# Interleaving the four streams of a mixer loop: an even weave against an explicit list

## The chip, the cores and the metric

The kernel runs on all 8 cores of one Trainium2 chip. Each core takes one sequence of the batch. The time is the device time of the slowest core, in microseconds, as the median of repeated runs.

## The reference

One layer on x of 8 x 2048 x 1024, float32. A combined projection feeds a short gated convolution and a gated DeltaNet (4 heads of 128, chunks of 64 tokens); their outputs go through `w_out` and are added to x. A mixture of 32 experts follows (best group, then two experts in it), and a last norm.

```python
h = rms_norm(x, mix_norm_g); proj = h @ w_in
a_h, a_b, a_c, d_q, d_k, d_v, d_z, d_beta, d_alpha = jnp.split(proj, split_idx, axis=-1)
y_a = short_conv_mixer(a_h, a_b, a_c, conv_a_w, conv_a_norm_g)     # b * conv(c * h), group norm
# gated DeltaNet: q, k, v = silu(conv(...)), q and k normalised, chunks of 64:
uw = triangular_solve(eye + L, rhs)        # L from k k^T, beta and the decay
v_new = u_i - w_i @ state
o_i = qd_i @ state + a_i @ v_new
state = state * exp(gl_i) + kd_i^T @ v_new  # serial over the chunks
x = x + concat([y_a, rms_norm(o, norm_g) * silu(z)]) @ w_out
h = rms_norm(x, ffn_norm_g)
x = x + hier_moe(h, router_group_w, router_expert_w, w_gate, w_up, w_down)
out = rms_norm(x, final_norm_g)
```

## The kernel before

The mixers work on 8 blocks of 256 tokens, each in four streams. A is the projection with norm (X), gates (G1, G2), convolution mixer (H, C, B, S) and q, k, v, z (Q, Z, KN). B builds the chunk matrices of the DeltaNet: decay (bg, e0, e1), k k^T and q k^T (kk, qk), the inverse by repeated squaring (nt, n1 to n5, b1 to b4, r1 to r5) and w0, w1. C is the recurrence over four chunks (V0, K0 to V3, K3) with the output norm (E0, E1). D is the output projection (W), the second norm (N), the router's transposes and logits (T, L), the choice of experts (R) and the slots that are scattered to memory (RK). While block b is in B and C, block b+1 is in A and block b-1 in D. All five engines walk through one common list, `PLAN`, and do their own part of each step, with semaphores between them, so an engine never takes a later step before an earlier one. `weave` spreads the steps of A and D evenly over those of B and C. A, D and the E steps share four PSUM banks in the order of the list; B and C use the other four. GpSimd also issues 30 casting transfers of expert weights, one at every 15th step. The experts' stage follows when all blocks are through.

In the loop the list before reads, for one block (the number is the block relative to B's):

```
B0.bg B0.e0 A1.X B0.e1 A1.G1 B0.kk D-1.W00 B0.qk A1.H0 B0.nt D-1.W01 B0.n1 A1.C0 B0.b1 A1.G2 B0.kt0 D-1.W10
B0.r1 A1.B0 B0.n2 D-1.W11 B0.b2 A1.H1 B0.kt1 A1.S0 B0.r2 D-1.N0 B0.n3 A1.C1 B0.b3 D-1.N1 B0.vt0 A1.Q0 B0.r3
A1.B1 B0.n4 D-1.T00 B0.b4 A1.Q1 B0.vt1 D-1.T01 B0.r4 A1.S1 B0.n5 A1.Q2 B0.r5 D-1.L0 B0.w0 A1.Q3 B0.w1 D-1.T10
C0.V0 A1.Q4 C0.K0 A1.Q5 C0.V1 D-1.T11 C0.K1 A1.Z0 C0.V2 D-1.L1 C0.K2 A1.Z1 C0.V3 A1.KN0 C0.K3 D-1.R C0.E0
A1.KN1 C0.E1 D-1.RK
```

Of the kernel before, what the change touches and what calls it, by code (L numbers as in the profile page):

```python
# [14 lines left out]
D = 1024  # L15
# [9 lines left out]
NB = S // TB  # L25
# [25 lines left out]
A_ORDER = ["X", "G1", "H0", "C0", "G2", "B0", "H1", "S0", "C1", "Q0", "B1", "Q1", "S1", "Q2", "Q3", "Q4", "Q5", "Z0", "Z1", "KN0", "KN1"]  # L51
B_ORDER = ["bg", "e0", "e1", "kk", "qk", "nt", "n1", "b1", "kt0", "r1", "n2", "b2", "kt1", "r2", "n3", "b3", "vt0", "r3", "n4", "b4", "vt1", "r4", "n5", "r5", "w0", "w1"]
C_ORDER = ["V0", "K0", "V1", "K1", "V2", "K2", "V3", "K3", "E0", "E1"]
D_ORDER = ["W00", "W01", "W10", "W11", "N0", "N1", "T00", "T01", "L0", "T10", "T11", "L1", "R", "RK"]
# [27 lines left out]
EMPTIED = {"X": ("Aa", "LNX"), "G1": ("Aa", "BA"), "G2": ("Aa", "GC"), "KN0": ("Aa", "KL0"), "KN1": ("Aa", "KL1"), "Z0": ("Aa", "SZ0"), "Z1": ("Aa", "SZ1")}  # L82
# [12 lines left out]
EMPTIED["RK"] = ("Dd", "SL")  # L95


def weave(main, fill):

    out, j = [], 0  # L100
    for i, t in enumerate(main):
        out.append(t)
        while j < len(fill) and (j + 1) * len(main) <= (i + 1) * len(fill):
            out.append(fill[j])
            j += 1
    return out + fill[j:]


def block_plan():

    plan = [("A", 0, n) for n in A_ORDER]
    for i in range(NB):
        main = [("B", i, n) for n in B_ORDER] + [("C", i, n) for n in C_ORDER]
        fill = [("D", i - 1, n) for n in D_ORDER] if i else []
        nxt = [("A", i + 1, n) for n in A_ORDER] if i + 1 < NB else []
        plan += weave(main, weave(nxt, fill) if nxt else fill)
    return plan + [("D", NB - 1, n) for n in D_ORDER]


PLAN = block_plan()  # L120
SHARED = [t for t in PLAN if (t[0] in "AD" and t[2] in EMPTIED) or (t[0] == "C" and t[2] in ("E0", "E1"))]
USE = {t: k for k, t in enumerate(SHARED)}
SHARED_BANKS = (0, 1, 2, 7)


CAST_FROM = 24
CAST_EVERY = 15

PRE_EXPERTS = [n for n in range(NE) if n % 3 == 2]
CAST_EXPERTS = [n for n in range(NE) if n % 3 != 2]  # L130
# [29 lines left out]
def build():  # L160
# [23 lines left out]
    out = nc.dram_tensor("out", [S, D], F32, kind="ExternalOutput").ap()  # L184
# [51 lines left out]
    def emptied(tok):  # L236

        stream, name = EMPTIED[tok[2]]
        s, c = SEM[stream]
        return s, c.at(tok[1], name)  # L240
# [208 lines left out]
    def sp_program(e):  # L449
# [12 lines left out]
            e.dma_start(out=xt[:, t, :], in_=x_tok[t * 128:(t + 1) * 128, :]).then_inc(d_xt[t], 16)  # L462
        e.wait_ge(s_kp, 1)
        e.dma_start(out=Tv.rearrange("(p a c) o -> p a (c o)", a=2, c=TR // 8), in_=zt[:, None, :].to_broadcast([128, 2, TR // 8])).then_inc(d_z, 16)
        for st, b, n in PLAN:
            if st == "A" and n == "KN1" and b + 1 < NB:

                e.wait_ge(s_Ag, Ag.at(b, "KB1"))
                e.wait_ge(s_Aa, Aa.at(b, "KE1"))
                e.dma_start(out=xs, in_=x_blk[b + 1]).then_inc(d_x, 16)  # L470
            elif st == "D" and n == "N1":
                for t in range(2):
                    e.wait_ge(s_Dd, Dd.at(b, "X%d1" % t))
                    e.dma_start(out=x1d[(2 * b + t) * 128:(2 * b + t + 1) * 128, :], in_=xt[:, (2 * b + t) % 3, :]).then_inc(d_x1s[t], 16)
            elif st == "D" and n == "T01":
                for t in range(2):
                    e.wait_ge(s_Dd, Dd.at(b, "H%d" % t))
                    e.dma_start(out=H2[(2 * b + t) * 128:(2 * b + t + 1) * 128, :], in_=h2b[:, t, :]).then_inc(d_h2[t], 16)
            elif st == "D" and n in ("L0", "RK"):
                t = 0 if n == "L0" else 1  # L480
                k = 2 * b + t
                if k + 3 < NT:

                    e.wait_ge(d_x1s[t], 16 * (b + 1))
                    e.wait_ge(s_fill, USE[("D", b, "T%d1" % t)] + 1)
                    e.wait_ge(s_Dd, Dd.at(b, "H%d" % t))
                    e.wait_ge(s_Da, Da.at(b, "SS%d" % t))
                    e.dma_start(out=xt[:, k % 3, :], in_=x_tok[(k + 3) * 128:(k + 4) * 128, :]).then_inc(d_xt[k % 3], 16)
# [52 lines left out]
    def cast_weights(e, k):  # L541

        m, c = PRE_EXPERTS[k // 3], k % 3
        e.dma_start(out=Wb[m * 128:(m + 1) * 128, 4096 * c:4096 * c + 4096].rearrange("p (a c) -> p a c", a=2), in_=w_exp[m * 128:(m + 1) * 128, 4096 * c:4096 * c + 4096].rearrange("p (a c) -> p a c", a=2)).then_inc(d_pre[m], 16)


    def pool_program(e):
# [44 lines left out]
            v += 4  # L592
        e.wait_ge(s_kp, 34)

        ncast, nstep = 0, 0
        for st, b, n in PLAN:
            par = b % 2
            nstep += 1
            if nstep > CAST_FROM and (nstep - CAST_FROM) % CAST_EVERY == 0 and ncast < 3 * len(PRE_EXPERTS):

                cast_weights(e, ncast)
                ncast += 1
            if st == "A":
# [5 lines left out]
                elif n[0] == "Q":  # L609
                    i = int(n[1])  # L610
# [154 lines left out]
    def pe_program(e):  # L765
# [4 lines left out]
        def shared_bank(tok):  # L770
            k = USE[tok]
            if k >= 4:
                s, v = emptied(SHARED[k - 4])
                e.wait_ge(s, v)
# [2 lines left out]
        def b_bank(b, name):  # L777
            return 3 + (Bp.pos[name] - 1) % 4

        for st, b, n in PLAN:  # L780
            par = b % 2
            if st == "A":
                bk = shared_bank((st, b, n))
# [167 lines left out]
            elif st == "C":  # L951
                j = int(n[1])
# [4 lines left out]
            elif st == "D" and n in EMPTIED:  # L957
                bk = shared_bank((st, b, n))
                if n[0] == "W":
                    t, dh = int(n[1]), int(n[2])  # L960
# [7 lines left out]
                elif n[0] == "T":  # L968
                    t, hh = int(n[1]), int(n[2])
# [4 lines left out]
                elif n[0] == "L":  # L974
                    t = int(n[1])
# [168 lines left out]
    def act_program(e):  # L1144
        e.wait_ge(d_small, 16 * 10)
        e.activation(out=ab_s[:, 0, :], in_=ab_s[:, 0, :], func=AF.Exp).then_inc(s_kd, 1)
        e.wait_ge(s_kp, 34)
        for st, b, n in PLAN:
            par = b % 2
            if st == "A":  # L1150
                k = USE[(st, b, n)]
# [70 lines left out]
                elif n[0] == "Q":  # L1222
                    i = int(n[1])
# [92 lines left out]
            elif st == "C":  # L1316
                j = int(n[1])
# [9 lines left out]
            elif st == "D":  # L1327
                if n in ("W01", "W11"):
                    t = int(n[1])
# [5 lines left out]
                elif n in ("N0", "N1"):  # L1335
                    t = int(n[1])
# [6 lines left out]
                elif n[0] == "T":  # L1343
                    t, hh = int(n[1]), int(n[2])
# [101 lines left out]
    def dve_program(e):  # L1446
# [35 lines left out]
                        e.wait_ge(s_Ad, Ad.at(b, "MS%s%d" % ("ab"[j], u)))  # L1482
                    e.scalar_tensor_tensor(out=ycv[:, u, j, :], in0=prod[:, 2 * u + j, tap:tap + TB], scalar=caw_s[:, 2 * u + j, tap:tap + 1], in1=ycv[:, u, j, :], op0=ALU.mult, op1=ALU.add).then_inc(s_Ad, 1)

        for st, b, n in PLAN:
            par = b % 2
            if st == "A":
                k = USE[(st, b, n)]
# [104 lines left out]
            elif st == "C" and n[0] == "E":  # L1593
                j = int(n[1])
# [6 lines left out]
            elif st == "D":  # L1601
# [3 lines left out]
                if n[0] == "W":  # L1605
                    t, dh = int(n[1]), int(n[2])
# [3 lines left out]
                elif n in ("N0", "N1"):  # L1610
                    t = int(n[1])
                    e.wait_ge(s_Da, Da.at(b, "RR%d" % t))
                    e.scalar_tensor_tensor(out=h2b[:, t, :], in0=xt[:, (2 * b + t) % 3, :], scalar=r2[:, t:t + 1], in1=g2bc[:], op0=ALU.mult, op1=ALU.mult).then_inc(s_Dd, 1)
                elif n[0] == "T":
                    t, hh = int(n[1]), int(n[2])
                    e.wait_ge(s_Da, Da.at(b, "HI%d%d" % (t, hh)))
                    e.tensor_tensor(out=f2(xlo[:, 4 * hh:4 * hh + 4, :]), in0=ps(bk), in1=f2(xhi[:, 4 * hh:4 * hh + 4, :]), op=ALU.subtract).then_inc(s_Dd, 1)
                elif n[0] == "L":
                    t = int(n[1])
# [193 lines left out]
    with nc.Block() as block:  # L1813
        block.sync(sp_program)
        block.scalar(act_program)
        block.vector(dve_program)
        block.gpsimd(pool_program)
        block.tensor(pe_program)
# [42 lines left out]
```

## Time and profile before

| | before |
|---|---|
| median of 3 runs | 1709.38 us (1709.04 to 1723.06) |
| profiled execution | 1711.18 us, span of its slowest core 1709.6 us |
| spans of the cores | 1686.8 to 1709.6 us |
| TensorE (PE) busy | 1154.0 us, 68% |
| VectorE (DVE) busy | 775.3 us, 45% |
| ScalarE (ACT) busy | 767.7 us, 45% |
| GpSimd (POOL) busy | 460.0 us, 27% |
| chain that ended last | PE 38%, DMA 16%, issue 15%, DVE 14%, ACT 13% |

The chain that ended last is followed back from the last instruction, each step to what released it; "issue" is time in which an engine waited for nothing that the profile shows. The profile's clock is the share of full speed that TensorE was granted. The loop lasts to about 930 us, its last D steps to about 962 us.

### The profile page before, as it was taken

To read this page: it belongs to the slowest core of one execution; us is meant where nothing else is said; L and a number is where in the kernel's file an instruction comes from. 1 tells how busy PE (TensorE), PEld (TensorE's weight loads), DVE (VectorE), ACT (ScalarE), POOL (GpSimd) and SP (SyncE) were. 2 spreads that over 40 slices of the span, in tenths; PEclk is the share of its full clock that TensorE was granted. 3 is DMA by queue.
4 is the path that set the end of the run, shared out by engine and by line. 5 is a ranking of instruction groups with operands and counts; after the bars stand their busy time and mean duration, and the time that the engine had idled before them with its cause. 6 is when DMAs were issued, how large, how long until landed. Compare 5 with 4: busy or idle time off the path is not lost.

```text
span 1709.6 us, 30656 instructions; the slowest of 8 cores (1686.8 to 1709.6 us)
## 1 busy us (share of the span) xinstructions
PE 1154.0 (68%) x10383; PEld 765.3 (45%) x10383; DVE 775.3 (45%) x1518; ACT 767.7 (45%) x1256; POOL 460.0 (27%) x599
## 2 busy tenths in 40 slices
PE   0758585684874857838656182778978888888836
PEld 0536263362552634616433161456655655565612
DVE  0636364472663644736544630334433344344418
ACT  0445355354452543534523130455544565455727
POOL 4121201212103021021121442433544443354200
PEclk9968596786976967859765596899999999999968
DMA  9703243232334423324380329789988988998289
GB/s 168 139 28 68 54 100 87 60 90 61 88 63 87 100 62 73 77 62 108 66 149 23 113 49 203 148 190 215 178 181 190 212 160 201 207 176 180 51 285 312
DMA packets 58615, 216.51 MB, mean 127 GB/s; under 512 B 19856, under 2 KB 20304, under 8 KB 41312
## 3 DMA queue, kind: packets, MB, share of 16 engines
q0 software_dynamic: 34960, 127.01, 41.7%
q1 hardware_dynamic: 23504, 87.53, 15.2%
q8 instruction: 89, 1.46, 0.3%
q14 instruction: 62, 0.51, 0.1%
HBM read 495.72 MB, written 73.16 MB: 333 GB/s over the span
## 4 chain that ended last, share of the span: by engine, by line
PE 38%; DMA 16%; issue 15%; DVE 14%; ACT 13%; POOL 2%; DVEq 1%; SPq 1%; ACTq 0%; POOLq 0%
DMA xw<-w_exp,widx 11%; PE psum L814 7%; PE psum L1066 5%; PE psum L1048 5%; PE psum L967 4%; PE psum L1030 3%; DVE hT L1493 3%; PE psum L1037 2%; DMA ab_s<-dtb 2%; PE psum L1084 2%; ACT xw L1382 2%; DMA w<-Ys_scr 2%; DVE St L1591 1%; DVE acc L1474 1%; PE psum L830 1%
## 5 line engine op out<-in xcount | busy, mean ns | idle before, releaser
L814 PE MATMUL psum<-hT,win 128*128 128x256 bf16 x1792 | 245.4, 298 | 0.0
L1382 ACT CAST xw<-xw 128x2048 bf16<-128x2048 f32 x90 | 167.9, 1898 | 111.4 <-DMA xw<-w_exp,widx 110.9
L814 PEld LDWEIGHTS psum<-hT,win 128*128 128x128 bf16 x1792 | 182.5, 106 | 36.8
L1066 PE MATMUL psum<-xw,xoT 128*128 128x512 bf16 x480 | 123.8, 417 | 76.4 <-ACT xw L1382 76.4
L1755 DVE CAST xw<-xw 128x2048 bf16<-128x2048 f32 x90 | 107.7, 1224 | 92.8 <-DMA xw<-w_exp,widx 92.8
L1048 PE MATMUL psum<-w,hmid 128*96 128x512 bf16 x512 | 118.0, 384 | 7.8 <-DVE hmid L1762 6.3
L1474 DVE SCALAR_TENSOR_TENSOR acc<-raw,dcw_s,acc 128x256 f32<-128x256 f32 x288 | 117.5, 476 | 3.0 <-ACT acc L1236 2.8
L1066 PEld LDWEIGHTS psum<-xw,xoT 128*128 128x128 bf16 x480 | 49.4, 105 | 140.3 <-issue 99.5
L1037 PE MATMUL psum<-xbT,w 128*128 128x192 bf16 x1024 | 91.8, 249 | 7.1 <-DMA w<-w_exp 5.5
L1030 PE MATMUL psum<-xbT,w 128*128 128x192 bf16 x1024 | 93.4, 252 | 3.5 <-issue 3.5
L1030 PEld LDWEIGHTS psum<-xbT,w 128*128 128x128 bf16 x1024 | 88.7, 100 | 12.4 <-issue 5.9
L1084 PE MATMUL psum<-xw,hmT 128*128 128x512 bf16 x240 | 63.0, 410 | 43.9 <-DVE hmT L1787 21.9
L713 POOL DMA_INDIRECT xw<-w_exp,widx x30 | 30.8, 1025 | 229.4 <-ACT osil L1411 107.1
L1037 PEld LDWEIGHTS psum<-xbT,w 128*128 128x128 bf16 x1024 | 86.5, 99 | 7.8 <-issue 7.6
L1048 PEld LDWEIGHTS psum<-w,hmid 128*96 128x96 bf16 x512 | 61.3, 125 | 51.5 <-issue 10.8
L720 POOL DMA_INDIRECT Ys_scr<-Yo,sidx x64 | 63.7, 995 | 65.7 <-DVE hmT L1787 30.4
L1745 DVE CAST Yo<-psum 96x512 bf16<-96x512 f32 x64 | 44.0, 687 | 73.7 <-PE psum L1048 55.8
L621 POOL COPY halo<-raw 128x6 f32<-128x6 f32 x48 | 14.5, 303 | 218.3 <-ACT raw L1232 212.8
L1762 DVE TENSOR_TENSOR hmid<-sil,psum 128x768 bf16<-128x768 f32 x32 | 30.5, 954 | 91.9 <-PE psum L1037 46.3
L1493 DVE SCALAR_TENSOR_TENSOR hT<-acc,g_s,rbc 128x256 bf16<-128x256 f32 x64 | 45.5, 780 | 54.9 <-ACT rbc L1164 54.9
L698 POOL DMA_INDIRECT xb<-H_scr,gidx x64 | 63.4, 991 | 23.7 <-issue 14.3
L830 PE MATMUL psum<-GU,bd_f 128*128 128x512 f32 x16 | 16.4, 1127 | 77.3 <-POOL GU L635 77.3
(324 smaller groups left out, 2265.1 us busy)
## 6 DMA issues: line engine op xcount, KB each, us to landing
w<-w_exp POOLq DMA_DIRECT2D x66, 1024.0 KB
Wb_scr<-w_exp POOLq DMA_DIRECT2D x30, 1024.0 KB, 8.9
w<-Wb_scr SPq DMA_DIRECT2D x30, 1024.0 KB
acc<-x_blk SPq DMA_DIRECT2D x8, 1024.0 KB, 6.5
xt<-x_tok SPq DMA_DIRECT2D x16, 512.0 KB, 8.1
x_scr<-xt SPq DMA_DIRECT2D x16, 512.0 KB, 3.9
xw<-x_scr SPq DMA_DIRECT2D x16, 512.0 KB
w<-Ys_scr SPq DMA_DIRECT2D x32, 256.0 KB, 8.2
```

What stands on the lines that cost most here:

```text
L720: e.indirect_dma_start(out=Ys, out_offset=bass.IndirectOffsetOnAxis(ap=sidx[0:RP, 32 * r + n:32 * r + n + 1], axis=0), in_=Yo[:, n % NYO, ...
L814: mm = e.matmul(ps(bk, TB, TB * j), lhsT=win[:, i0 + j, kc, :], rhs=hT[:, kc, :], start=(kc == 0), stop=(kc == 7))
L967: mm = e.matmul(ps(bk), lhsT=src, rhs=wout[:, kc, dh * 512:(dh + 1) * 512], start=(kc == 0), stop=(kc == 7))
L1030: mm = e.matmul(ps(fc // 2, CAP, (fc % 2) * CAP), lhsT=wgt[s][0][:, kc, fc * 128:(fc + 1) * 128], rhs=xbT[:, par, kc, :], start=(kc == 0), ...
L1037: mm = e.matmul(ps(2 + fc // 2, CAP, (fc % 2) * CAP), lhsT=wgt[s][1][:, kc, fc * 128:(fc + 1) * 128], rhs=xbT[:, par, kc, :], start=(kc == ...
L1048: mm = e.matmul(ps(bk, 512, 0, 0, RP), lhsT=hmid[:, par, fc, r * RP:(r + 1) * RP], rhs=wgt[s][2][:, fc, dh * 512:(dh + 1) * 512], start=(f ...
L1066: mm = e.matmul(ps(bk), lhsT=xoT[:, kc, :], rhs=w[:, kc, :], start=(kc == 0), stop=(kc == 7))
L1084: mm = e.matmul(ps(bk), lhsT=hmT[:, fc, :], rhs=wgo[2][:, fc, dh * 512:(dh + 1) * 512], start=(fc == 0), stop=(fc == 3))
L1382: e.copy(out=wov[:, 4096 * c + lo:4096 * c + hi], in_=stage[:, 4096 * c + lo:4096 * c + hi]).then_inc(s_cA, 1)
L1474: e.scalar_tensor_tensor(out=acc[:, i, j * TB:(j + 1) * TB], in0=raw[:, sl, j, tap:tap + TB], scalar=dcw_s[:, TAPS[i][j], tap:tap + 1], in ...
L1493: ins = e.scalar_tensor_tensor(out=hT[:, kc, :], in0=xs[:, kc, :], scalar=g1_s[:, kc:kc + 1], in1=rbc[:], op0=ALU.mult, op1=ALU.mult)
L1755: e.tensor_copy(out=wov[:, 4096 * c + lo:4096 * c + hi], in_=stage[:, 4096 * c + lo:4096 * c + hi]).then_inc(s_cV, 1)
```

## The change

`PLAN` is replaced by `ORDER`, one list for each engine, written out for one block and repeated. The five lists are one list, with the steps left out in which an engine does nothing. W0.0 to W0.3 are the places of the casting transfers, four a block.

```diff
-PLAN = block_plan()
-SHARED = [t for t in PLAN if ...]
+TURN = {
+    "SP": """
+        D-1.N1 D-1.T01 D-1.L0 D-1.RK A1.KN1""",
+    "ACT": ...
+    "DVE": """
+        C-1.K3 C-1.E0 C-1.E1 B0.bg D-1.W00 D-1.W01 D-1.W10 B0.kk B0.qk A1.X D-1.W11 B0.kt0 B0.r1 A1.G1 A1.H0 B0.kt1 B0.r2 D-1.N0 A1.C0 B0.vt0 A1.G2 A1.B0
+        D-1.N1 B0.r3 D-1.T00 D-1.T01 A1.S0 A1.C1 A1.Q0 A1.B1 A1.Q1 B0.vt1 B0.r4 D-1.L0 A1.S1 B0.r5 D-1.T10 A1.Q2 A1.Q3 D-1.T11 A1.Q4 A1.Q5 A1.Z0 C0.K0 D-1.L1
+        C0.K1 D-1.R C0.K2 D-1.RK""",
+    "POOL": """
+        B0.bg W0.0 B0.e0 B0.e1 B0.kk W0.1 A1.B0 A1.Q0 A1.B1 A1.Q1 A1.Q2 W0.2 A1.Q3 A1.Q4 A1.Q5 A1.Z1 A1.KN0 W0.3 D-1.RK A1.KN1""",
+    "PE": """
+        C-1.K3 C-1.E0 C-1.E1 B0.bg B0.e0 B0.e1 D-1.W00 D-1.W01 D-1.W10 B0.kk B0.qk A1.X B0.nt B0.n1 B0.b1 D-1.W11 B0.kt0 B0.r1 B0.n2 B0.b2 A1.G1 A1.H0 B0.kt1
+        B0.r2 B0.n3 B0.b3 A1.C0 B0.vt0 A1.G2 A1.B0 A1.H1 B0.r3 B0.n4 B0.b4 D-1.T00 D-1.T01 A1.S0 A1.C1 A1.Q0 A1.B1 A1.Q1 B0.vt1 B0.r4 B0.n5 D-1.L0 A1.S1 B0.r5
+        D-1.T10 A1.Q2 B0.w0 B0.w1 A1.Q3 D-1.T11 C0.V0 A1.Q4 A1.Q5 A1.Z0 C0.K0 D-1.L1 C0.V1 A1.Z1 C0.K1 C0.V2 A1.KN0 C0.K2 D-1.RK C0.V3 A1.KN1""",
+}
+def in_order(engine):
+    steps = []
+    for i in range(-2, NB + 3):
+        for word in TURN[engine].split():
+            place, n = word.split(".")
+            b = i + int(place[1:])
+            if 0 <= b < NB:
+                steps.append((place[0], b, n))
+    return steps
+ORDER = {engine: in_order(engine) for engine in TURN}
+SHARED = [t for t in ORDER["PE"] if ...]
...
-        for st, b, n in PLAN:
+        for st, b, n in ORDER["PE"]:        # and so on each engine
...
-            if nstep > CAST_FROM and (nstep - CAST_FROM) % CAST_EVERY == 0 and ncast < 3 * len(PRE_EXPERTS):
+            if st == "W" and ncast < 3 * len(PRE_EXPERTS):
                 cast_weights(e, ncast)
```

## Rows read from the trace of the kernel before

**Rows 1.** Stretches: length, busy us by engine, granted clock, DMA share, GB/s
```profile
160.00:260.00 100.00, 71.96 (x704) 46.14 (x702) 50.79 (x107) 47.60 (x96) 14.73 (x25) 0.76 0.36 80
360.00:460.00 100.00, 63.42 (x600) 40.27 (x600) 47.15 (x123) 41.51 (x82) 20.24 (x27) 0.74 0.38 78
560.00:660.00 100.00, 62.53 (x633) 41.21 (x631) 53.67 (x128) 45.85 (x89) 19.26 (x32) 0.74 0.31 65
```

**Rows 2.** Chain of waits, 250 to 500 us: start us, us, what
```profile
300.75 1.06 POOL GU L635
...
414.86 1.06 POOL GU L635
416.06 2.06 PE psum L830 x2
...
424.09 1.88 PE psum L787 x8
...
427.10 5.96 DVE hT L1493 x8
433.20 0.57 PE psum L792 x16
```

**Rows 3.** Timeline of VectorE, 394 to 436 us: start us, us, what, [idle before <-releaser]
```profile
395.65 0.15 DVE L1630 TENSOR_REDUCE m_gm<-Lg 128x2 f32<-128x8 f32 x1
...
400.36 0.16 DVE L1663 TENSOR_TENSOR gt<-m_a,m_gp 128x2 f32<-128x2 f32 x1
...
407.51 0.69 DVE L1600 TENSOR_TENSOR yB<-psum,ro 128x512 bf16<-128x512 f32 x1 [0.17 <-DVE ro L1596]
408.12 0.21 DVE L1669 TENSOR_TENSOR m_sl<-psum,ebase 128x64 f32<-128x64 f32 x1
...
410.01 0.17 DVE L1676 CAST dv<-m_d 128x2 int32<-128x2 f32 x1
418.35 0.69 DVE L1556 TENSOR_TENSOR Xg<-psum,t_cum 128x512 f32<-128x512 f32 x1 [8.17 <-PE psum L830]
```

More of the change, by code:

```diff
@@ L95 @@
 EMPTIED["RK"] = ("Dd", "SL")
[L98 to L117, printed above, removed]
@@ L120 @@
-PLAN = block_plan()
-SHARED = [t for t in PLAN if (t[0] in "AD" and t[2] in EMPTIED) or (t[0] == "C" and t[2] in ("E0", "E1"))]
+TURN = {
+    "SP": """
+        D-1.N1 D-1.T01 D-1.L0 D-1.RK A1.KN1""",
+    "ACT": """
+        C-1.K3 C-1.E0 C-1.E1 B0.bg B0.e0 B0.e1 D-1.W01 A1.X B0.nt B0.n1 B0.b1 D-1.W11 B0.n2 B0.b2 A1.G1 A1.H0 D-1.N0 B0.n3 B0.b3 A1.C0 A1.G2 A1.B0 D-1.N1
+        A1.H1 B0.n4 B0.b4 D-1.T00 D-1.T01 A1.S0 A1.C1 A1.Q0 A1.Q1 B0.n5 A1.S1 D-1.T10 A1.Q2 B0.w0 B0.w1 A1.Q3 D-1.T11 C0.V0 A1.Q4 A1.Q5 A1.Z0 C0.K0 C0.V1
+        A1.Z1 C0.K1 C0.V2 D-1.R A1.KN0 C0.K2 C0.V3 A1.KN1""",
+    "DVE": """
[9 more added lines that the diff above has]
+}
@@ L122 @@
+def in_order(engine):
[8 more added lines that the diff above has]
+ORDER = {engine: in_order(engine) for engine in TURN}
+SHARED = [t for t in ORDER["PE"] if (t[0] in "AD" and t[2] in EMPTIED) or (t[0] == "C" and t[2] in ("E0", "E1"))]
 USE = {t: k for k, t in enumerate(SHARED)}
@@ L123 @@
 SHARED_BANKS = (0, 1, 2, 7)
-CAST_FROM = 24
-CAST_EVERY = 15
 PRE_EXPERTS = [n for n in range(NE) if n % 3 == 2]
@@ L464, in sp_program @@
         e.dma_start(out=Tv.rearrange("(p a c) o -> p a (c o)", a=2, c=TR // 8), in_=zt[:, None, :].to_broadcast([128, 2, TR // 8])).then_inc(d_z, 16)
-        for st, b, n in PLAN:
+        for st, b, n in ORDER["SP"]:
             if st == "A" and n == "KN1" and b + 1 < NB:
@@ L593, in pool_program @@
         e.wait_ge(s_kp, 34)
-        ncast, nstep = 0, 0
-        for st, b, n in PLAN:
+        ncast = 0
+        for st, b, n in ORDER["POOL"]:
             par = b % 2
-            nstep += 1
-            if nstep > CAST_FROM and (nstep - CAST_FROM) % CAST_EVERY == 0 and ncast < 3 * len(PRE_EXPERTS):
+            if st == "W" and ncast < 3 * len(PRE_EXPERTS):
                 cast_weights(e, ncast)
@@ L778, in b_bank @@
             return 3 + (Bp.pos[name] - 1) % 4
-        for st, b, n in PLAN:
+        for st, b, n in ORDER["PE"]:
             par = b % 2
@@ L1147, in act_program @@
         e.wait_ge(s_kp, 34)
-        for st, b, n in PLAN:
+        for st, b, n in ORDER["ACT"]:
             par = b % 2
@@ L1483, in conv_mix @@
                     e.scalar_tensor_tensor(out=ycv[:, u, j, :], in0=prod[:, 2 * u + j, tap:tap + TB], scalar=caw_s[:, 2 * u + j, tap:tap + 1], in1=ycv[:, u, j, :], op0=ALU.mult, op1=ALU.add).then_inc(s_Ad, 1)
-        for st, b, n in PLAN:
+        for st, b, n in ORDER["DVE"]:
             par = b % 2
```

## The prediction

> The change acts in the mixer loop, from about 60 to 930 us. No engine is full there: in each stretch of 100 us TensorE is busy for 62 to 72 us at a granted clock of about 0.75, VectorE for 47 to 56, and DMA is at a third [rows 1]. So waits set the pace. The GU multiply of one block starts at 300.75 and that of the next at 414.86: 114.1 us for each block [rows 2, 3].
>
> Two stretches of that period hold little work. First, block b+1's GU multiply stands behind block b-1's RK on GpSimd: after the last yB of the E steps (408.2) come the small RK operations and the scatters, and GU ends at 415.92, the bg matmul starting at 416.06: 7.9 us. VectorE idles 8.17 us before Xg [rows 2, 3]. Second, X is taken right behind e0: the squares, the sum, the two rbc steps and the 5.96 us of hT follow one another, and TensorE, after X ends at 425.97, has nothing until 433.20: 7.2 us [rows 2]. The new order puts RK ahead of V3, so that GU can run during E0 and E1, and puts W00, W01, W10, kk and qk ahead of X, with nt, n1 and b1 to run during hT. I take 7 us for each gap.
>
> Against this, R (395.65 to about 400.5, 4.9 us, now beside the E steps) and RK (1.9 us) [rows 3] stand on VectorE between the St updates of the recurrence, and three output matmuls stand ahead of the Neumann chain's kk. Since Q4, Q5 and Z0 now also stand between V0 and K0, I give back 3 us. Net 11 us a block. There are seven such boundaries: 77 us. The weight casts move 1 MB each either way and DMA has room, and the expert part from 970 us on is as it was.
>
> The strongest way to the other side: the stretched recurrence (R, RK and the conv taps of Q4 and Q5 in front of the St updates, W steps in front of kk) costs 15 us a block where the gaps give 14, and the time ends at about 1717 us.
>
> I predict 1632 us, with a range of 1585 to 1692. Chances: 0.83 faster by over 1%, 0.09 within 1%, 0.08 slower by over 1%.

## The result, and the profile after

The changed kernel takes 1562.8 us in the median of four runs, where the kernel before takes 1709.2 us beside it: a ratio of 0.9107, with a 95% interval of 0.9019 to 0.9195. It is faster by some 146 us, far more than the 77 us forecast, and below the range of 1585 to 1692 us. In some executions, whatever the kernel, the cores of one die show a lower granted clock and take longer: one of these four runs (1634.8 us) is such a one and not in the ratio, and of the profile of the run with R and RK put back late, below, only cores 4 to 7 are read for this reason.

| | before | after |
|---|---|---|
| median | 1709.2 us | 1562.8 us |
| profiled execution | 1711.18 us, span 1709.6 us | 1556.84 us, span 1555.3 us |
| first GU to last GU, core 3 | 95.9 to 865.9: 770.0 us | 96.7 to 713.4: 616.7 us |
| the same, all cores | 766.8 to 771.6 us | 608.4 to 620.6 us |
| last GU to the end, core 3 | 843.7 us | 841.9 us |

GU is the product on GpSimd at the head of step bg, once a block. The whole difference lies between the first and the last of them, in seven periods of the loop. They follow from the starts of GU in the two traces (differences, in us):

| period | 1 | 2 | 3 | 4 | 5 | 6 | 7 |
|---|---|---|---|---|---|---|---|
| before | 90.2 | 114.6 | 114.1 | 112.8 | 112.9 | 113.0 | 112.4 |
| after | 72.5 | 96.0 | 98.0 | 87.4 | 87.5 | 88.2 | 87.1 |

The stretches of the kernel after that answer to those of [rows 1] (length, busy us by engine, granted clock, DMA share, GB/s):

```profile
160.00:260.00 100.00, 76.78 (x794) 52.12 (x793) 56.85 (x146) 56.16 (x112) 17.93 (x31) 0.78 0.45 81
360.00:460.00 100.00, 81.62 (x792) 53.18 (x792) 64.33 (x150) 57.06 (x114) 24.69 (x39) 0.80 0.48 96
560.00:660.00 100.00, 84.82 (x1006) 59.85 (x1004) 67.25 (x166) 56.43 (x120) 19.81 (x34) 0.83 0.41 88
```

The same loop as one stretch, first the kernel before, then the one after:

```profile
96.00:866.00 770.00, 513.76 (x5233) 337.89 (x5233) 399.77 (x957) 350.09 (x700) 139.38 (x227) 0.77 0.35 76
```

```profile
97.00:713.00 616.00, 494.40 (x5232) 338.98 (x5232) 384.92 (x953) 346.73 (x697) 132.69 (x224) 0.79 0.45 88
```

The work is the same. TensorE is busy for 494 us against 514, and idle for 122 us (616 - 494) against 256. The granted clock rose only from 0.77 to 0.79. Of the 154 us between the two stretches 134 are idle time. Where it was idle is told by its waits in the loop (engine, line waited for: us in total, times, longest). The kernel before:

```profile
PE psum L830 <- POOL GU L635: 66.2, 7, 11.1
PE psum L956 <- ACT o L1320: 47.3, 14, 5.2
PE psum L792 <- DVE hT L1493: 39.5, 7, 6.1
PE psum L787 <- ACT hT L1158: 30.3, 7, 4.6
PE psum L941 <- ACT vnew L1310: 24.5, 20, 2.9
PE psum L913 <- DVE Rf L1580: 14.3, 7, 2.3
```

The kernel after (lines are 9 higher, so L839 is bg, L965 E, L796 X, L940 the state's part of V, L950 K):

```profile
PE psum L940 <- ACT Sb L1324: 37.9, 21, 3.2
PE psum L796 <- ACT hT L1167: 27.9, 7, 11.1
PE psum L965 <- ACT o L1329: 16.4, 13, 1.8
PE psum L905 <- DVE Rr L1589: 12.1, 7, 2.1
PE psum L882 <- ACT Bn L1305: 8.9, 7, 1.4
PE psum L839 <- POOL GU L644: 6.7, 3, 6.0
```

The waits for GU and for E0 and E1 (o) fell from 113.5 to 23.1 us, and that of G1 for hT (39.5 us) is gone. New is a wait of V for the state, Sb, of 37.9 us, while that of K for vnew fell from 24.5 to 5.8 us (PE psum L950): the waits inside the recurrence rose in all from 26.4 to 43.7 us. The wait of X for the squares (hT) is still 27.9 us, with one of 11.1 us.

The boundary itself, in the kernel before (start us, us, what, [idle before <-releaser]). St is the state of the recurrence; its last update in the block, on VectorE:

```profile
394.61 1.12 DVE L1591 SCALAR_TENSOR_TENSOR St<-St,t_egl,psum 128x128 f32<-128x128 f32 x4 [6.71 <-PE psum L941]
```

ScalarE behind it:

```profile
396.79 0.21 ACT L1355 ACTIVATE m_ge<-m_ge 128x8 f32<-128x8 f32 x1
399.51 0.20 ACT L1357 ACTIVATE m_e<-m_e 128x2 f32<-128x2 f32 x1 [2.52 <-DVE m_gp L1655]
399.62 0.58 ACT L1320 ACTIVATE o<-psum 128x512 bf16<-128x512 f32 x1
...
402.40 0.58 ACT L1272 ACTIVATE rmt<-psum 128x512 f32<-128x512 f32 x1
403.07 0.63 ACT L1274 ACTIVATE rmt<-rmt 128x512 f32<-128x512 f32 x1
403.61 0.58 ACT L1320 ACTIVATE o<-psum 128x512 bf16<-128x512 f32 x1
```

The square o of E0 stands behind R's two exponentials, and the second of these waits for R's long run of small operations on VectorE. KN1's two rmt operations stand between E0 and E1. The kernel after, the last St update and ScalarE at the same place:

```profile
445.94 1.12 DVE L1600 SCALAR_TENSOR_TENSOR St<-St,t_egl,psum 128x128 f32<-128x128 f32 x4 [1.28 <-PE psum L950]
```

```profile
447.15 0.62 ACT L1324 CAST Sb<-St 128x512 bf16<-128x512 f32 x1 [1.04 <-DVE St L1600]
447.67 0.59 ACT L1329 ACTIVATE o<-psum 128x512 bf16<-128x512 f32 x1
...
450.46 0.58 ACT L1329 ACTIVATE o<-psum 128x512 bf16<-128x512 f32 x1
```

and GpSimd:

```profile
444.57 1.03 POOL L678 DMA_INDIRECT Tv_scr<-tokid,dv  x1 [0.64 <-DVE m_d L1683]
...
448.34 0.96 POOL L678 DMA_INDIRECT Tv_scr<-tokid,dv  x1 [0.27 <-issue]
449.32 1.27 POOL L637 TENSOR_TENSOR kb<-acc,rmt 128x512 bf16<-128x512 f32 x1
450.54 1.04 POOL L644 TENSOR_TENSOR GU<-u,t_g 128x512 f32<-128x512 f32 x1
451.54 1.03 POOL L647 TENSOR_TENSOR MB<-maskL,t_nb 128x512 bf16<-128x512 bf16 x1
```

GU starts with the second o, no longer after the end of everything. It still stands behind the four scatters of RK and the product kb of KN1 on GpSimd, one right behind the other, but these now begin ahead of the last St update (444.57). One steady period, from GU to GU, core 3, by the starts of the operations in the two traces (the one after is a block later than that of [rows 2]):

| stretch | before (GU at 414.9) | after (GU at 450.5) |
|---|---|---|
| GU to V0 | 67.6 us | 55.5 us |
| V0 to the last St update | 24.5 us | 27.0 us |
| last St update to the next GU | 20.7 us | 5.0 us |

In the last four periods the three stretches are 67.6, 24.5 to 24.6 and 20.3 to 20.9 us before, and 55.5 to 56.5, 26.1 to 27.0 and 4.6 to 5.0 us after.

### The profile page after: what moved, and what is told of

It is laid out like the page before. It is cut to its first block, busy times and chain, and to the rows that moved or that the text cites. A ratio compares the mean times of both kernels' runs of the same rounds, so it can differ in the third digit from the quotient of the medians.

```text
span 1555.3 us, 30656 instructions; the slowest of 8 cores (1523.0 to 1555.3 us)
## 1 busy us (share of the span) xinstructions
PE 1131.0 (73%) x10383; PEld 764.9 (49%) x10383; DVE 765.1 (49%) x1518; ACT 766.3 (49%) x1256; POOL 457.7 (29%) x599
## 4 chain that ended last, share of the span: by engine, by line
PE 39%; DMA 18%; issue 14%; ACT 12%; DVE 12%; POOL 2%; DVEq 1%; SPq 1%; ACTq 0%; another core or an unknown queue 0%; POOLq 0%
DMA xw<-w_exp,widx 12%; PE psum L823 7%; PE psum L1075 5%; PE psum L1057 5%; PE psum L1039 3%; PE psum L976 3%; PE psum L1046 3%; DVE acc L1483 3%; DMA acc<-x_blk 3%; DMA ab_s<-dtb 2%; PE psum L1093 2%; ACT xw L1391 2%; DVE St L1600 2%; DMA w<-Ys_scr 1%; PE psum L1027 1%
## 5 line engine op out<-in xcount | busy, mean ns | idle before, releaser
L823 PE MATMUL psum<-hT,win 128*128 128x256 bf16 x1792 | 228.3, 289 | 0.8
L1386 ACT CAST Yo<-psum 96x512 bf16<-96x512 f32 x64 | 37.2, 582 | 69.9 <-PE psum L1057 50.0
L796 PE MATMUL psum<-hT,ones_b 128*128 128x256 bf16 x64 | 11.3, 337 | 73.6 <-ACT hT L1167 73.6
L1600 DVE SCALAR_TENSOR_TENSOR St<-St,t_egl,psum 128x128 f32<-128x128 f32 x128 | 35.9, 342 | 56.8 <-PE psum L950 56.2
## 6 DMA issues: line engine op xcount, KB each, us to landing
Wb_scr<-w_exp POOLq DMA_DIRECT2D x30, 1024.0 KB, 11.3
w<-Wb_scr SPq DMA_DIRECT2D x30, 1024.0 KB, 10.1
```

Source lines behind the costliest of these rows:

```text
L823: mm = e.matmul(ps(bk, TB, TB * j), lhsT=win[:, i0 + j, kc, :], rhs=hT[:, kc, :], start=(kc == 0), stop=(kc == 7))
L1600: ins = e.scalar_tensor_tensor(out=St[:, h, :], in0=St[:, h, :], scalar=t_egl[:, par, u:u + 1], in1=ps(4, 128, 128 * h), op0=ALU.mult, op1 ...
```

## Experiments

Theory 1: R and RK stood on the one serial way from the last St update to the next block's GU, and for far more than the 7 us forecast. Theory 2: the first half of the block (W and kk ahead of X, the squaring chain beside hT) makes the gain. Theory 3: no single place, the close packing of the whole list and the clock make it.

**R and RK early in the even order.** `move` takes a step out of the common list and puts it ahead of another, in each block but the first (which has no D steps beside it).

```diff
 PLAN = block_plan()
+move(PLAN, ("D", "R"), ("C", "K2"))
+move(PLAN, ("D", "RK"), ("C", "V3"))
```

> The even order of before, with one change: the expert choice R goes ahead of K2 and the slots with their scatters, RK, ahead of V3. In the kernel before, 20.8 us pass from the last St update of a block to the next GU multiply, in the changed kernel 4.7 us. Theory 1 (R and RK stood on the way from the last St update to the next block's GU): about 12 us less a block, seven times, so 1625 us, with that stretch down to 9 us or less. Theory 2 (the gain comes from the first half, where W00 to W10 and kk fill TensorE before X and the squaring chain runs beside hT): R and RK are worth the 4 to 5 us a block that they had in my forecast's net, so 1675 to 1680 us. Theory 3 (the close packing of the whole list and the higher clock make the gain, no single place): under 3 us a block, 1690 us or more.

Measured: 1669.8 us, ratio 0.9716 (0.9631 to 0.9802), 45 us less than the 1715.0 us of the kernel before, which was measured beside this kernel and the next three. By the time alone this is nearer to theory 2 than to theory 1's 1625 us. The trace (core 7) shows both what was gained and where it went. In its block from 609.7 us the stretch behind the last St update is 7.8 us, 13 less than before. But V0 to the last St update takes 27.3 us against 24.5, and in three of the seven periods X comes 2.5 to 5 us later after GU than the 9.2 us of before. Its waits on TensorE:

```profile
PE psum L798 <- ACT hT L1169: 40.7, 7, 9.2
PE psum L803 <- DVE hT L1504: 38.9, 7, 6.1
PE psum L967 <- ACT o L1331: 26.3, 13, 4.2
PE psum L952 <- ACT vnew L1321: 23.3, 20, 2.9
PE psum L841 <- POOL GU L646: 17.9, 7, 6.0
```

The wait for GU fell from 66.2 to 17.9 us, that of X for the squares rose from 30.3 to 40.7 us. The squares need the load of the next x, which is issued behind KN1; with a shorter boundary it is no longer there in time, and the squares waited 10.2 us in all for it in three blocks, where before they never did. The boundary fell by as much as theory 1 said; the time did not.

**The new first half in the even order.** From bg to r3 each block's steps are put in this order, the rest stays.

```diff
+HEAD = """bg e0 e1 D.W00 D.W01 D.W10 kk qk A.X nt n1 b1 D.W11 kt0 r1 n2 b2 A.G1 A.H0 kt1 A.C0 r2 A.G2 A.B0 D.N0 n3 A.H1 b3 A.S0
+    A.C1 D.N1 vt0 A.Q0 r3"""
-PLAN = block_plan()
+PLAN = new_head(block_plan())
```

> The even order of before, with the first half of the block (bg to r3) in the changed kernel's manner: W00, W01, W10, kk and qk ahead of X, nt, n1, b1, W11, kt0, r1, n2, b2 between X and G1. R and RK stay at the end. From GU to V0 the kernel before takes 67.6 us, the changed one 56 us. Theory 1: the first half is the smaller part, about 7 us a block, so 1660 us. Theory 2: it is the larger part, 11 to 12 us a block or more, so 1625 us or less. Theory 3: under 4 us a block, 1680 us or more, as the rest of the list is still spread evenly.

Measured: 1664.3 us, ratio 0.9669 (0.9542 to 0.9795), 51 us less. That is theory 1's figure: the first half is worth about 7 us a block. GU to V0 is 58 to 63 us in its later periods, and all of that comes ahead of kk, which starts 10.6 to 11.6 us after GU instead of 18.8; from kk to V0 it takes 47 to 52 us, before 48.8. Only up to kt1 is this the changed kernel's order: there S0, C1 and Q0 stand behind r3. The wait for GU is as large as before (10.1 us each time in the six periods below, before 9.5 us):

```profile
PE psum L843 <- POOL GU L648: 60.7, 6, 11.2
PE psum L969 <- ACT o L1333: 47.5, 14, 4.8
```

**Both together.**

```diff
+PLAN = new_head(block_plan())
+move(PLAN, ("D", "R"), ("C", "K2"))
+move(PLAN, ("D", "RK"), ("C", "V3"))
```

> The even order of before with both changes, R and RK early and the new first half. Theories 1 and 2 (two separate stretches of one serial way): the two gains add up, and together they make most of the 146 us: 1560 to 1590 us. Theory 3: the two together stay above 1620 us, since the second half, still spread evenly, holds the rest of the gain.

Measured: 1599.6 us, ratio 0.9319 (0.9232 to 0.9406), 115 us less, 10 us above the upper end of what theories 1 and 2 gave and well below theory 3's bound. The two parts alone make 45 + 51 = 96 us, 19 us less than both together. Some 11 us of these are shown by the traces: with R and RK early alone X came 10.6 us late in all for want of the load, and with W00 to qk ahead of X the squares wait for it by 1.5 us at most, on three of the eight cores. Theory 3 falls as the main cause: the second half is spread evenly here, and 115 of the 146 us are there.

**R and RK late in the changed order.**

```diff
-    "ACT": C-1.K3 C-1.E0 C-1.E1 ... C0.V2 D-1.R A1.KN0
+    "ACT": C-1.K3 D-2.R C-1.E0 C-1.E1 ... C0.V2 A1.KN0
-    "DVE": C-1.K3 C-1.E0 C-1.E1 B0.bg ... C0.K1 D-1.R C0.K2 D-1.RK
+    "DVE": C-1.K3 D-2.R C-1.E0 C-1.E1 D-2.RK B0.bg ... C0.K1 C0.K2
-    "POOL": B0.bg ... W0.3 D-1.RK A1.KN1
+    "POOL": D-2.RK B0.bg ... W0.3 A1.KN1
-    "PE": C-1.E1 B0.bg ... C0.K2 D-1.RK C0.V3
+    "PE": C-1.E1 D-2.RK B0.bg ... C0.K2 C0.V3
```

> The changed order, with R put back between K3 and E0 and RK behind E1, as the even order has them. Theory 1: the stretch from the last St update to the next GU grows from 4.7 to some 17 us and, less 2 to 3 us that the recurrence gets back without R between its St updates, the kernel loses about 10 us a block: 1630 us. Theory 2: under 5 us a block, 1600 us or less. Theory 3: as theory 2.

Measured: 1632.9 us, ratio 0.9483 (0.9395 to 0.9571), 70 us more than the changed kernel (64 us by the two ratios) and close to theory 1's 1630 us. From the first to the last GU it takes 677 to 680 us on cores 4 to 7, against 608 to 621 us on the same cores without the move, some 62 us more. On core 7 the last St update and the next GU lie 18.8 us apart in every period but the first, against 4.6 to 5.0 us in the changed kernel (core 3), and V0 to the last St update takes 24.4 to 25.3 us, against 26.1 to 27.0. The chain of waits of core 5:

```profile
559.83 0.58 PE psum L965
...
562.07 0.76 DVE ro L1605
...
568.17 0.96 POOL Tv_scr L678
...
569.40 0.96 POOL Tv_scr L678
570.38 1.06 POOL GU L644
```

The second o (559.10) and GU are again 11.3 us apart; without the move it is 0.1 us. All of E1, RK and the scatters are back ahead of the next block.

**KN0 and KN1 early as well, in the even order with both changes.**

```diff
+move(PLAN, ("A", "KN0"), ("C", "V3"))
+move(PLAN, ("A", "KN1"), ("C", "K3"))
```

> The kernel with the even order, R and RK early and the new first half (1599.6 us), and one more pair moved: KN0 goes ahead of V3 and KN1 ahead of K3, so that E0 and E1 follow one another. There the last St update and the next GU lie 7.5 us apart, against 4.8 us in the changed kernel. Theory 1 (the way across the block boundary holds what is left of the gain too): the 7.5 us come down to about 5 and the next block's x load, which waits for KN1, starts earlier; some 3 us a block, 1575 to 1582 us. Theory 3 (what is left sits in the close packing of the second half, from r3 to V3): no change, 1595 to 1603 us.

Measured: 1593.2 us, ratio 0.9280 (0.9209 to 0.9351) against 0.9319 (0.9232 to 0.9406) without it. The two can't be told apart by the times; the loop, first to last GU, is 642.5 to 652.2 us on the eight cores against 646.1 to 657.6. Theory 1's 1575 to 1582 us was not reached. The stretch behind the last St update did shrink, in the period from 553.4 us to 1.7 us, but the step between the third and the fourth St update grew from 7.3 to 10.4 us. Here the shorter boundary gave its time back ahead of itself. As `move` leaves the first block as it was, the 12.2 us from its last St update to the next GU stayed too (1.7 us in the changed kernel).

**The casting transfers apart from the x load, in the changed order.**

```diff
-        B0.bg W0.0 B0.e0 B0.e1 B0.kk W0.1 A1.B0 A1.Q0 A1.B1 A1.Q1 A1.Q2 W0.2 A1.Q3 A1.Q4 A1.Q5 A1.Z1 A1.KN0 W0.3 D-1.RK A1.KN1
+        B0.bg B0.e0 B0.e1 B0.kk W0.0 A1.B0 A1.Q0 W0.1 A1.B1 A1.Q1 A1.Q2 W0.2 A1.Q3 A1.Q4 W0.3 A1.Q5 A1.Z1 A1.KN0 D-1.RK A1.KN1
```

> The changed order, with only the places of the four 1 MB casting transfers on GpSimd moved: behind kk, Q0, Q2 and Q4, so that none is issued from about 20 us before the load of the next block's x to 10 us after it. In the changed kernel three of four are issued within 21 us around that load, which takes 6.5 us at best and up to 20.6 us in the second and third block; X then waits for it, and these two periods last 96.0 and 98.0 us against 87.5 us later on. If the casts make the load slow: it lands in 6 to 9 us, all periods come to 87 to 89 us, and the time to about 1545 us. If the load is slow there for another reason (the cores still run in phase in the first blocks and load at the same moment): no change, 1557 to 1568 us. If the casts' places are part of what made the changed kernel fast: slower, over 1570 us.

Measured: 1545.5 us, ratio 0.9012 (0.8939 to 0.9086), where the changed kernel has 0.9107 (0.9019 to 0.9195). The intervals overlap, but the loop is 592.0 to 603.1 us on the eight cores against 608.4 to 620.6. In the kernel after, the chain of waits (core 3) at the start of the third period:

```profile
263.98 1.28 POOL kb L637
265.39 20.58 DMA acc<-x_blk
286.11 1.92 ACT hT L1167
288.16 1.88 PE psum L796 x8
```

and its stretches there (columns as in [rows 1]):

```profile
265.00:272.00 7.00, 6.19 (x12) 2.52 (x13) 6.13 (x6) 1.90 (x4) 2.82 (x4) 0.61 1.04 115
272.00:280.00 8.00, 5.02 (x53) 2.36 (x51) 3.45 (x5) 3.52 (x7) 5.02 (x5) 1.00 0.97 136
280.00:288.00 8.00, 0.00 (x0) 0.00 (x0) 0.00 (x0) 1.89 (x1) 0.00 (x0) 0.54 0.97 132
```

The 1 MB of x takes 20.6 us while the core's DMA engines are full with casting transfers, of which three (issued at 257.34, 267.20 and 278.60) are in flight during the load, and TensorE does nothing for 8 us. Times to landing on core 3, first in the kernel after, then with the casts apart:

```profile
DMA to landing us min/median/max: 7.1/9.9/20.6
```

```profile
DMA to landing us min/median/max: 4.8/5.7/6.7
```

With the casts apart all periods but the first are 86.1 to 89.2 us (core 5), and no load of x on any core runs beside a cast of its own core. The cores still load in phase at first (162.8 to 171.7 us), and it takes 4.7 to 4.9 us: being in phase alone does not slow it. So the casts' places were no part of the gain: they cost 17 us of it.

## Why the forecast had the right cause and half of the size

**That waits and not a full engine set the pace: right.** (VectorE's 47 to 56 us in 100 are 47 to 54 by the rows; nothing hangs on it.) From the first to the last GU, GpSimd's product at the head of each block's step bg, the kernel lost 153 us of its 770 us while TensorE's busy time fell by only 19 us; its idle time fell from 256 to 122 us.

**The first gap, RK and its scatters between the last yB (the gated output of the norm steps E0, E1) and the bg matmul, 7 us a block: this is the step that failed, by more than half.** The main cause of the measured gain is that the expert choice (R) and its slots (RK) are no longer ordered between the last update of the recurrence's state (St) and the next block's GU. I counted from the end of the last yB, as if all before it had to be there. In fact GU needs neither yB nor the output norm; it came behind them only because RK stood behind R, E0 and E1 in the common order and GU behind RK. (The output matmuls W and kk do wait for yB, further on.) Counted from the last St update the stretch fell from 20.25 us (394.61 to 414.86) to 4.60 us (445.94 to 450.54), 15.7 us a block. Read from the two traces, 6.7 us of it are RK and the scatters, which I had. 4.6 us are E1's norm and yB, which I took for fixed. 3.3 us are R ahead of E0: I wrote that R ran "beside the E steps", but the trace of before shows ScalarE idle for 2.52 us, waiting for R's result, with E0's square right behind it. 1.2 us are the k norm step KN1 between E0 and E1. With R and RK alone put back late in the changed kernel the stretch was 18.8 us again and the kernel took 1632.9 us instead of 1562.8: 62 us by the traces of cores 4 to 7, 70 us by the times, over two fifths of the gain, hang on these two steps. GpSimd still sets GU's start in the changed kernel, with RK's scatters and KN1's product directly ahead of it.

**The second gap, TensorE idle while hT (the normalised x) is made, 7 us a block: right, and about its size.** The wait of the gates' matmul for hT was 39.5 us in the loop and is gone. The even order with only its first half rearranged in this manner took 1664.3 us, 51 us less than before, 7 us a block. It pays since kk, the start of the serial squaring chain, no longer stands behind that idle time: it starts 10.6 us after GU instead of 18.8. From GU to V0, the first step of the recurrence, the block became 12.1 us shorter, though (67.6 to 55.5 us). The other 3.9 us lie between kk and V0 (48.8 to 44.9 us), a term that I put at nothing; with the first half alone rearranged that stretch stays at 47 to 52 us.

**That three output matmuls ahead of kk and R and RK between the St updates cost 3 us: right for the recurrence, which grew by 2.5 us (24.5 to 27.0).** With R and RK put back late it took 24.4 to 25.3 us, so they make most of it. The output matmuls ahead of kk cost nothing that shows, as X and its norm, which had stood there, took longer.

**That the two gaps can simply be added: roughly, but each alone gives less.** With R and RK early in the even order the kernel took 1669.8 us, 45 us less; with the new first half alone 1664.3 us, 51 us less; with both 1599.6 us, 115 us less. Alone, the shorter boundary ran into the load of the next x: its squares waited 10.2 us for it in three blocks. That wait is in no row of the kernel before, and with both changes, where X stands later, it is 1.5 us at most.

**That DMA has room: wrong in two periods of the slowest core.** By the mean share (0.31 to 0.38) it has. But the new list issues three casting transfers of 1 MB within 21 us around the load of x. In the second and third period that load took 20.1 and 20.6 us on the slowest core, and these periods lasted 96.0 and 98.0 us where the later ones took 87.5. With only the casts put elsewhere the kernel took 1545.5 us, and these periods 89.2 and 87.9 us. The full effect of a later period, 25.3 us, times seven makes 177 us, and the loop gained 153: some 17 us of the difference are these two periods, and 7.6 us the first one, which has no R and RK to move and takes 72.5 us with either place of the casts.

The sum, then: 15.7 + 12.1 - 2.5 = 25.3 us in the period read and 24.7 to 25.4 us in each of the last four, 17.7, 18.6 and 16.1 us in the first three, 153 us in all; forecast were 7 + 7 - 3 = 11 us, seven times.

**What stays open.** Between the even order with both changes (1599.6 us) and the changed kernel (1562.8 us) lie 37 us. By the traces of their slowest cores the loops differ by 39 us. 11 us of them are the first period (83.6 against 72.5 us), where the last St update and the next GU lie 12.2 us apart against 1.7. The second and third period are alike. The last four hold 29 us, 7 a block: 3 us from the last St update to GU (7.5 to 8.0 us against 4.6 to 5.0) and 4 us from kk to V0. Moving the k norm steps KN0 and KN1 ahead of the last two steps of the recurrence, in all blocks but the first, brought only 6 us, which the times don't separate from none. Which steps of the closer order make the 4 us from kk to V0 is not shown: no run took that stretch alone, and the first half of the changed kernel wasn't put back by itself.

By the Trainium skill, "DMA: Bandwidth & Descriptors", section "Issuing engines are not separate DMA queues", transfers issued by different engines run on the same 16 DMA engines and interleave. The trace agrees: x is loaded by SyncE and the casts are issued by GpSimd, and with the share at 0.97 to 1.04 the load took 20.6 us, against 4.8 to 6.7 us on the same core with the casts apart.

## What to carry to other kernels

When several streams share one in-order list, price a step at a boundary from the last operation that the next block's first steps truly wait for, not from the last one that the profile shows ahead of it. Here, by the kernel's semaphores, GU itself waits for nothing of the recurrence, and e0, behind bg, for the last St update; everything after it can move, here 15.7 us instead of 7. In such a list a small operation that waits holds up all behind it on its engine, as R's exponential held up E0's square for 2.52 us on ScalarE: look at what stands behind each step on each engine, not only at how long the step is. After a shorter period, look again at the loads that are issued near its end, and keep bulk background transfers away from them.

## What the runs showed of the hardware

The 1 MB load of x lands in 4.8 to 6.7 us on core 3 without casting transfers beside it, and took up to 20.6 us where three of them were in flight during it. At the start of the second period of the changed kernel all eight cores issue it between 165.5 and 170.9 us, each with two or three casts in flight, and it took 11.5 to 20.1 us; two periods later, with the cores 22 us apart and one or two casts in flight, 6.3 to 10.0 us. With the casts apart and the cores still near to each other (162.8 to 171.7 us) it took 4.7 to 4.9 us. So the slow load needs the casts; how much the nearness of the cores adds to them is not shown, as later loads with three casts took 13.5 to 20.6 us too.

On VectorE the product ro (128x512, float32, both inputs in SBUF) took 0.74 us at best and 2.86 us at worst in the kernel after. The six of 16 that ran beside GU and MB on GpSimd took 2.48 to 2.86 us, the ten others 0.74 to 0.75 us. The long one below starts 0.12 us after GU on GpSimd (450.54) and ends 0.6 us after MB there ends (452.57):

```profile
450.66 2.48 DVE L1605 SCALAR_TENSOR_TENSOR ro<-zs,gdn_s,ro 128x512 f32<-128x512 f32 x1 [3.60 <-ACT ro L1335]
453.31 0.69 DVE L1609 TENSOR_TENSOR yB<-psum,ro 128x512 bf16<-128x512 f32 x1 [0.17 <-DVE ro L1605]
453.91 0.74 DVE L1605 SCALAR_TENSOR_TENSOR ro<-zs,gdn_s,ro 128x512 f32<-128x512 f32 x1
```

In the kernel before, where GpSimd does no such work at that moment, all 16 of them took 0.750 to 0.752 us. The Trainium skill, "SBUF — State Buffer", section "SBUF: two separate sides", says that VectorE and GpSimd share a pair of ports as an exclusive lock, also for a VectorE operation with two SBUF inputs beside a GpSimd operation that reads SBUF, and that the loser waits in full. The trace agrees in that the operation ends only 0.57 us behind the two GpSimd products, though that is less than the 0.75 us of an undisturbed one. No run here separates it from another cause. Xg, behind it on VectorE, starts 4.9 us after GU instead of 3.5.
